# Products of ones ahead of the first weights, wide products first, and the opening's transfers by tiles, in a decoder trunk on one core

### What is the reference?

```python
D_MODEL = 2048; SEQ = 256; DEPTH = 2; D_FF = 5632

def rms_norm(x, g):
    y = x * lax.rsqrt(jnp.mean(x * x, axis=-1, keepdims=True) + EPS)
    return y * g

def parallel_mixer(h, w_in, w_out, ...):
    proj = jnp.einsum('bsd,de->bse', h, w_in)          # 2048 -> 7168
    aq, ak, av, rq, rk, rv, rg = jnp.split(proj, offs, axis=-1)
    a_out = diff_attention(aq, ak, av, ...)
    r_out = retention(rq, rk, rv, rg)
    return jnp.einsum('bse,ed->bsd', jnp.concatenate([a_out, r_out], -1), w_out)

def conv_ffn(h, w_up, conv_w, conv_b, w_down):
    u = jnp.einsum('bsd,df->bsf', h, w_up)
    y = conv_b + sum(shift(u, tap) * conv_w[CONV_WIDTH - 1 - tap] for tap in range(CONV_WIDTH))
    val, gate = jnp.split(y, 2, axis=-1)
    return jnp.einsum('bsf,fd->bsd', jax.nn.silu(gate) * val, w_down)

def reference(x, ...):
    for l in range(DEPTH):
        h = rms_norm(x, mix_norm[l])
        x = x + (parallel_mixer(h, ...) if l % 2 == 0 else pool_mixer(h, ...))
        x = x + conv_ffn(rms_norm(x, ffn_norm[l]), w_up[l], conv_w[l], conv_b[l], w_down[l])
    return rms_norm(x, final_norm)
```

### What does the change do?

TensorE runs eight 128x128 products of `ones` into bank 7 of PSUM, whose content nothing reads, as soon as `ones` is written and before it first waits for weights. In `first_unit` the two products of h's high half with `hi` come first and wait for `hi` alone; the two with `lo` follow behind their own wait. The transfer of x's tile 1 is issued by ScalarE, behind that of the gains, and no longer by SyncE. The weights of units 2 and 3 come as four transfers of 256 KB each with a semaphore each, as units 0 and 1 did, and ScalarE waits tile by tile.

```diff
--- before.py
+++ after.py
@@ -32,6 +32,7 @@
 LAM_INIT = 0.8 - 0.6 * math.exp(-0.3 * 0)
 POOL_WINDOWS = (2, 4, 8, 16)
 RAW_SLOTS = 4
+WARM_UP = 8
 KT = 4
 
 
@@ -193,7 +194,7 @@
 
         x_in = [sem(f"x_in{i}") for i in range(4)]
         x_tile = [sem(f"x_tile{i}") for i in range(6)]
-        w_tile = [sem(f"w_tile{i}") for i in range(6)]
+        w_tile = [sem(f"w_tile{i}") for i in range(12)]
         g_in = sem("g_in")
         c_in = sem("c_in")
         table_in = sem("table_in")
@@ -390,7 +391,7 @@
 
                     for kt in range(KT):
                         t = 4 * n + kt
-                        if t:
+                        if t > 1:
                             sp.dma_start(x[:, t], tiles(xT)[:, t]).then_inc(x_piece(n, kt), 16)
                         sp.dma_start(raw[:, n, kt], win[:, t, c:c + COLS]).then_inc(w_piece(n, kt), 16)
                         if not t:
@@ -398,6 +399,9 @@
                     continue
                 if n < 4:
                     sp.dma_start(x[:, 4 * n:4 * n + 4], tiles(xT)[:, 4 * n:4 * n + 4]).then_inc(x_in[n], 16)
+                    for kt in range(KT):
+                        sp.dma_start(raw[:, n, kt], win[:, 4 * n + kt, c:c + COLS]).then_inc(w_piece(n, kt), 16)
+                    continue
                 unit(win, 4 * (n % 4), slice(c, c + COLS), n, n % 4, KT * (n - 3) if n >= 4 else None)
                 if n == 4:
                     for dst, src in CONSTS:
@@ -560,12 +564,15 @@
 
                 for kt in range(KT):
                     t = KT * n + kt
-                    pe.wait_ge(lo_done, t + 1)
+                    pe.wait_ge(hi_done, t + 1)
                     pe.wait_ge(h_hi, t + 1)
                     for b in range(2):
-                        xh = h[:, t, b * P:(b + 1) * P]
-                        pe.matmul(acc[:, b, :], xh, hi[:, kt, :], start=t == 0, stop=False, skip_group_check=True)
-                        pe.matmul(acc[:, b, :], xh, lo[:, kt, :], start=False, stop=False, skip_group_check=True)
+                        pe.matmul(acc[:, b, :], h[:, t, b * P:(b + 1) * P], hi[:, kt, :], start=t == 0, stop=False,
+                                  skip_group_check=True)
+                    pe.wait_ge(lo_done, t + 1)
+                    for b in range(2):
+                        pe.matmul(acc[:, b, :], h[:, t, b * P:(b + 1) * P], lo[:, kt, :], start=False, stop=False,
+                                  skip_group_check=True)
                     pe.wait_ge(h_lo, t + 1)
                     for b in range(2):
                         mm = pe.matmul(acc[:, b, :], h[:, t, S + b * P:S + (b + 1) * P], hi[:, kt, :], start=False,
@@ -692,6 +699,10 @@
                 pe.matmul(ps[0:BD, 4, 0:SPAN], relb[:, :], onehot[:, :], start=True, stop=True).then_inc(strip_mm, 1)
                 pe.wait_ge(lam_prod, 1)
                 pe.matmul(ps[:, 5, 0:2], ones[:, :], lamp[:, 0:2], start=True, stop=True).then_inc(lam_sum, 1)
+
+            pe.wait_ge(setup, 1)
+            for _ in range(WARM_UP):
+                pe.matmul(ps[:, 7, 0:P], ones[:, :], ones[:, :], start=True, stop=True, skip_group_check=True)
 
             for n in range(U_OUT):
                 G, j = divmod(n, 4)
@@ -914,6 +925,7 @@
                 a_.activation(mixed[:, 2 * n:2 * n + 2, 0:S], mt[:, :, :], ACT.Copy).then_inc(mix_hi, 1)
 
             sc_e.dma_start(gains[:, :, :], norm_g).then_inc(g_in, 16)
+            sc_e.dma_start(x[:, 1], xT.rearrange("(k p) s -> p k s", p=P)[:, 1]).then_inc(x_piece(0, 1), 16)
 
             sc_e.wait_ge(setup, 2)
             a_.activation(spare[:, :], eps[:, :], ACT.Copy)
@@ -932,8 +944,11 @@
                         h_one(n, kt, 0)
             for n in range(2, 4):
                 sc_e.wait_ge(x_in[n], 16)
-                h_one(n, 0, 0)
-                w_hi(n, 0, n, 16, lambda kt: h_one(n, kt + 1, 0) if kt < 3 else None)
+                for kt in range(KT):
+                    h_one(n, kt, 0)
+                    sc_e.wait_ge(w_piece(n, kt), 16)
+                    sc_e.wait_ge(w_used, KT * (n - 1) + kt + 1)
+                    a_.activation(hi[:, kt, :], raw[:, n, kt, :], ACT.Copy).then_inc(hi_done, 1)
             def beside_hi(n):
 
                 def between(kt):
```

### What does the profiler show before the change?

The page is one execution under the profiler, slowest core; times in us unless marked ns, Lnnn a source line. Parts: engine busy times, 40 slices in busy tenths (PEclk is TensorE's granted clock), DMA queues, the critical chain, the costliest instruction groups (busy, mean ns, idle before and its releaser), DMA issues.

```text
span 1913.1 us, 26817 instructions
## 1 busy us (share of the span) xinstructions
PE 1899.9 (99%) x8638; PEld 1578.5 (83%) x8638; DVE 1408.1 (74%) x2287; ACT 1064.8 (56%) x1792; POOL 50.6 (3%) x54
## 2 busy tenths in 40 slices
PE   8999999999999999999999999999999999999998
PEld 7888888888888888888888888888888888888887
DVE  6666967777777777777766677777787777766665
ACT  6545545556555565555554557555555555555544
POOL 0000522000000000000000000000000000000000
PEclk9999999999999999999999999999999999999999
DMA  7846545575788777786665555677778777755653
GB/s 265 288 149 208 201 157 176 197 251 193 242 243 248 241 241 229 248 247 219 220 210 189 195 176 177 227 234 233 249 245 243 233 236 246 245 179 199 218 198 110
DMA packets 231888, 416.26 MB, mean 218 GB/s; under 512 B 13539, under 2 KB 54028, under 8 KB 231820
## 3 DMA queue, kind: packets, MB, share of 16 engines
q1 hardware_dynamic: 200380, 370.22, 59.2%
q10 hardware_dynamic: 31440, 45.16, 8.0%
HBM read 383.85 MB, written 24.13 MB: 213 GB/s over the span
## 4 chain that ended last, share of the span: by engine, by line
PE 97%; DVE 1%; DMA 1%; ACT 0%; issue 0%; DVEq 0%; ACTq 0%
PE ps L584 29%; PE ps L587 29%; PE ps L586 29%; PE ps L489 4%; PE ps L493 2%; PE ps L551 1%; DVE lo L1226 0%; PE ps L567 0%; PE ps L568 0%; DMA sqacc<-turned_rows 0%; PE ps L571 0%; PE ps L555 0%; PE ps L759 0%; PE ps L761 0%; PE ps L616 0%; PE ps L683 0%
## 5 line engine op out<-in xcount | busy, mean ns | idle before, releaser
L827 ACT ACTIVATE hi<-raw 128x512 fp32r<-128x512 f32 x1352 | 841.1, 629 | 780.8 <-PE ps L587 706.5
L1226 DVE TENSOR_TENSOR lo<-raw,hi 128x512 fp32r<-128x512 f32 x1360 | 926.0, 697 | 474.5 <-ACT hi L827 462.6
L584 PE MATMUL ps<-hi,h 128*128 128x512 f32 x1824 | 715.4, 392 | 0.5 <-DVE lo L1226 0.5
L587 PE MATMUL ps<-hi,h 128*128 128x512 f32 x1824 | 710.9, 390 | 0.0
L586 PE MATMUL ps<-lo,h 128*128 128x512 f32 x1824 | 710.6, 390 | 0.0
L584 PEld LDWEIGHTS ps<-hi,h 128*128 128x128 f32 x1824 | 342.6, 188 | 75.2 <-DVE lo L1226 5.6
L587 PEld LDWEIGHTS ps<-hi,h 128*128 128x128 f32 x1824 | 342.6, 188 | 71.7
L586 PEld LDWEIGHTS ps<-lo,h 128*128 128x128 f32 x1824 | 342.8, 188 | 69.5
L584 PE MATMUL ps<-hi,act 128*128 128x512 f32 x608 | 237.0, 390 | 0.0
L587 PE MATMUL ps<-hi,act 128*128 128x512 f32 x608 | 236.8, 389 | 0.0
L586 PE MATMUL ps<-lo,act 128*128 128x512 f32 x608 | 236.8, 389 | 0.0
(11 more groups left out here) (196 smaller groups left out, 1140.8 us busy)
## 6 DMA issues: line engine op xcount, KB each, us to landing
raw<-in_w_up SPq DMA_DIRECT2D x176, 1024.0 KB, 5.7
raw<-in_w_down SPq DMA_DIRECT2D x88, 1024.0 KB, 5.1
raw<-in_w_in SPq DMA_DIRECT2D x54, 1024.0 KB, 7.1
turned_rows<-sqt ACTq DMA_DIRECT2D x42, 512.0 KB, 5.9
sqacc<-turned_rows ACTq DMA_DIRECT2D x168, 128.0 KB, 5.9
raw<-in_w_out SPq DMA_DIRECT2D x16, 1024.0 KB, 7.3
sqacc<-sqt SPq DMA_DIRECT2D x128, 32.0 KB, 1.8
raw<-in_pool_w SPq DMA_DIRECT2D x4, 1024.0 KB, 5.2
```

What stands on the lines that cost most here:

```text
L584: pe.matmul(acc[:, t, :], xh, hi[:, kt, :], start=first and kt == 0, stop=False, skip_group_check=True)
L587: mm = pe.matmul(acc[:, t, :], xl, hi[:, kt, :], start=False, stop=last and kt == KT - 1, skip_group_check=True)
L827: a_.activation(hi[:, kt, :], raw[:, slot, kt, :], ACT.Copy).then_inc(hi_done, 1)
L1226: ve.tensor_tensor(lo[:, kt, :], raw[:, slot, kt, :], hi[:, kt, :].bitcast(F32), ALU.subtract).then_inc(lo_done, 1)
```

### How long did it take before?

| | |
|---|---|
| time, median of 3 | 1916.48 us (1915.64 to 1917.23) |
| the profiled execution: its own time / its span | 1915.38 / 1913.1 us |
| TensorE busy | 1899.9 us, 99% of the span |
| VectorE busy / ScalarE busy | 1408.1 us (74%) / 1064.8 us (56%) |
| the chain that ended last | TensorE 97%, VectorE 1%, DMA 1% |
| `ones` in place | 0.84 + 0.17 = 1.01 us |
| first product of tile 0 / tile 1 / weights of tile 2 loaded | 5.15 / 7.95 / 10.13 us |
| DMA rate in 5 to 10 us / 10 to 30 us | 373 / 360 to 387 GB/s |

### Faster or slower?

The edit hardly moved the run time (-0.13%).

The changed kernel takes 1913.23 us (median of 20 runs, 1912.42 to 1914.37) where the kernel before takes 1915.66 us (20 runs, 1914.96 to 1917.88): 2.43 us less, ratio 0.9987 with a 95% interval of 0.9981 to 0.9993. The profiled execution took 1912.72 us with a span of 1910.5 us, 2.6 us shorter than before.

What follows compares the result with a forecast made beforehand. The prediction took TensorE, busy 99% of the span, to bound the kernel, with only the opening able to give time back. From 1916.5 us it subtracted 1.8 us saved by tile 2, giving 1914.7 us, range 1913.0 to 1916.8.

Steps and rivals of the forecast that it cites:

- 1916.5 - 1.8 = 1914.7 us.: Whole kernel: the starting time of 1916.5 us less 1.8 us saved in the opening gives 1914.7 us, 0.1% less.
- Only the opening can give time back, and what it gives reaches the end.: TensorE, busy 99% of the span, waits long only 5.1 us at the opening; gains there move the end equally.
- The opening runs at half pace, and ones bring the faster pace before the weights.: Opening: products start 0.43 us apart, later 0.23; eight ones from near 1.1 us fill TensorE until about 5.1 us.
- 2.4 us are lost, plus a gap of 0.6 us between the first two tiles.: Tiles 0 and 1: six products each cost 2.56 us instead of 1.36, losing 2.4 us, plus a 0.6 us gap.
- The pace rises near 6 us.: Opening with ones: products reach full pace near 6 us instead of 10.2, about 5 us after the first product.
- Tile 2 starts at 8.3 us instead of 10.13: 1.8 us saved.: End of the opening: tile 2 starts at about 8.3 us instead of 10.13, a saving of 1.8 us.
- Tile 1's weights come about 0.5 us earlier.: Opening: one 0.43 us issue leaves SyncE's queue, so tile 1's weights come about 0.5 us earlier.
- Whole units would give the gain back at tile 8; tiles carry it through.: Tile 8: whole units would lose the gain; by tiles the first 256 KB arrive some 2 us earlier, so it survives.
- The extra issues could starve TensorE later: 1918 us.: Strongest opposite case: extra SyncE issues delay later weights and ones run beyond 5 us, idling TensorE; about 1918 us.

### Why the forecast direction was right and its size too small

**The cause of the 2.4 us.** The change took time out of the opening: idle products of ones bring TensorE to its full pace before the second tile instead of near the end of it, and the weights arrive early enough to keep it fed. TensorE was busy for nearly all of the rest of the span before and after, so what the opening gained moved the end. The first product of tile 16 came 2.33 us earlier, and the last stage 2.64 us earlier. No part of the change gives this alone. With the ones taken out of the changed kernel tile 16 came at 28.65 instead of 27.11 us and the kernel took 1914.94 us, 0.8 less than before instead of 2.4: the largest single share, 1.5 us at tile 16, is TensorE's pace in tiles 0 and 1, where without ones nearly all products start 0.43 us apart instead of 0.23. But the ones alone, put into the kernel before, gave nothing that can be told from zero (1915.48 against 1915.76 us, ratio interval 0.9989 to 1.0007), because TensorE then waited for the weights, 0.84 us at tile 1 and 0.59 us at tile 8. Undoing one of the other parts made tile 16 later by 1.24 us (units 2 and 3 as whole transfers), 1.09 us (x's tile 1 back on SyncE's queue) and about 0.3 to 0.5 us (old order of the products), each read from one execution. The times of these three, 1914.04, 1913.98 and 1913.90 us in one run each, are 0.7 to 0.8 above the changed kernel's median and inside the spread of its runs, so these sizes hold to a few tenths. With the 1.54 us of the ones (1.7 by the medians) these sum to about 4.2 us or more, where the whole is 2.33: they are links of one chain, the later arrival at any link sets the start, and their worths must not be added.

**"1916.5 - 1.8 = 1914.7 us."** The measured time is 1.47 us below this, near the low end of the forecast's range. The larger part is the starting number: 1916.5 was the median of three runs, 20 runs gave 1915.66, 0.84 less. The other 0.63 us is the gain, forecast as 1.8 and measured as 2.43.

**"Only the opening can give time back, and what it gives reaches the end."** Right, to within 0.5 us: the distance from tile 16 to the last stage was 1872.5 to 1873.0 us in all eight kernels.

**"The opening runs at half pace, and ones bring the faster pace before the weights."** Right. Products of 512 columns start 0.43 us apart at first and 0.23 us apart later, which fits the two levels of the clock, 1.2 and 2.4 GHz, though the profile's granted clock reads 1.00 in both. The Trainium skill, page "TensorE: Matmul & The Clock Gate", section "Wait — 56ns, not 53.3ns?", gives 426.7 ns from start to start for 512 columns while the array is cold, and the trace agrees with 0.43 us; warm it gives 215.7 ns, and the trace shows about 227 in this kernel. Without ones the pace rose near 8.7 us, with eight of them near 5.3 in the changed kernel.

**"2.4 us are lost, plus a gap of 0.6 us between the first two tiles."** The gap was misread. The 0.59 us are idle time of the weight loads; between the products there is none, and the first of tile 1 starts 0.51 us behind the last of tile 0 instead of 0.43. From tile 0 to tile 2 the kernel before took 5.21 us, 2.49 more than the 2.72 of twelve products at full pace. The sum of the forecast did not use the 0.6.

**"The pace rises near 6 us."** It rose 0.7 us earlier. The 6 us were taken from the kernel before, where the pace rose some 5 us behind the first product. From the first product (or the first of ones) it was 3.7 us without ones (5.03 to about 8.7), 4.2 us in the changed kernel (1.06 to about 5.3) and 5.7 us in the kernel before with ones added (1.06 to about 6.8). Idle time in between doesn't explain it: the kernel before and the changed kernel without ones both have none between their products there, and they differ by over a microsecond. Why the moment differs stays open, and that it came at 5.3 us in this execution is in part luck. Tile 0 ended at 6.70 and not at 7.0.

**"Tile 2 starts at 8.3 us instead of 10.13: 1.8 us saved."** The step that mis-sized the gain, by two errors of 0.23 us each. Tile 2 started at 8.07 and not at 8.3, mostly by the earlier rise of the pace. And 10.13 is the start of the weight load of tile 2, while 8.3 was built as the start of a product; the first product stood at 10.36. Like with like, the forecast was 2.06 us, and the trace shows 10.36 - 8.07 = 2.29, where the forecast had 1.83.

**"Tile 1's weights come about 0.5 us earlier."** Too small: ScalarE took them up at 5.52 instead of 6.54 us, 1.02 us earlier, and 1.20 earlier than with that one transfer put back on SyncE's queue (6.72). SyncE issues one transfer every 0.47 us, and moving one of 128 KB also removed a hole behind 4.0 us in which the transfers fell to 57 GB/s; the rate stayed at 238 or more there. That the hole comes from the queue running short of issues was not measured by itself. The forecast's half microsecond would not have been enough: tile 1's lo, ready 1.35 us behind the start of its hi (5.52 to 6.87), would by this estimate have come at 7.39 us, and TensorE took it at 7.16. The Trainium skill, page "DMA: Bandwidth & Descriptors", section "Issuing engines are not separate DMA queues", says that using several issuing engines saves only the sequencer's time, which is usually small beside the transfer. Here the time at stake was more than twice the issue's 0.47 us, and the measurement decides.

**"Whole units would give the gain back at tile 8; tiles carry it through."** Right in kind, too strong in size: with units 2 and 3 whole TensorE waited 0.90 us at tile 8 and then for its lo, and tile 16 came 1.24 us later, at 28.35 us, but that is still 1.09 us earlier than before (29.44). By tiles the weights were at ScalarE at 14.42 us, 2.6 us earlier than before.

**"The extra issues could starve TensorE later: 1918 us."** This did not happen. Behind tile 0 the changed kernel's TensorE waits only 0.2 us and, in the last stage, 0.7 us; in the kernel before the same two entries are 0.5 and 0.7.

### What carries over to other kernels?

In a kernel like this one, whose TensorE is idle only in the opening, that is the one place where work can be placed for nothing: here idle products that ran until the first weights were there brought the full pace to the first real tiles. Take such a gain only together with the supply that it needs, and check tile by tile in the trace when each operand is there and when a faster TensorE will want it; the next late transfer swallows it otherwise. When two events are subtracted, take the same kind of row for both, product for product. When the forecast change is 0.1%, three runs are few for a starting time: here their median was 0.8 us too high, against a forecast gain of 1.8.

### What did the runs show of the hardware?

- Four ones with 1.95 us of idle time behind them were worth nothing: tile 2 started at 9.82 us, against 9.60 with none and 8.07 with eight. Whether it is the small number or the idle time, no run separates.
- With the transfer of x's tile 1 on SyncE's queue the rate fell to 49 to 57 GB/s for a moment behind 4.0 us in all three kernels that have it there; in the five others it stayed at 238 or more between 4.0 and 5.0 us.
- The moment at which the pace rises scatters for the same eight ones: between 5.0 and 5.5 us in four of the kernels with eight ones, near 6.8 us in the fifth (the kernel before with ones added), though all begin at 1.06 us. The Trainium skill, page "TensorE: Matmul & The Clock Gate", section "What's actually happening", says that the same kernel shows 6, 11 or 14 slow matmuls in different runs; these traces, one for each kernel, fit with that but can't prove it.
- The moment scatters without ones, too: near 10.0 us in the kernel before, whose first product starts at 5.15, and near 8.7 us in the changed kernel without ones, whose first starts at 5.03.
- The granted clock was 1.00 in the profile for the first 10 us of both kernels (before and changed), while in the kernel before the products' starts were 0.43 us apart up to about 10.0 us.
- A wait costs more than its idle time: behind one, the first two starts are 0.34 us apart (8.52 to 8.86 us with the ones alone) instead of 0.23 at full pace, and 0.56 instead of 0.43 at half pace (5.03 to 5.59 us without ones).
